# Tail sums of squares added on Pool before TensorE's sums, and x and modulation weights stored by piece and partition

## The edit

In the tail, ScalarE now writes its eight squares into a ring of four bf16 buffers. Pool adds the squares 0 to 3 into one bf16 sum and 4 to 6 into another, by five additions per segment with an f32 accumulator between; TensorE sums these two and the eighth square, three matmuls in place of eight. In the loads, the host stores x and the modulation weights by piece of 512 columns and by partition, so that a partition's 8 rows of 2 KB in DRAM become one run of 16 KB; the query and key-value columns become a tensor of their own with a run of 14 KB per partition instead of 8 rows of 1792 B. Two loads of x that cut it otherwise follow: the one of 128 rows by 1024 tokens now takes two rows of 2 KB per partition instead of one of 4 KB, and the one of the halo is two loads instead of one. The other columns of w_in are addressed without those taken out.

```diff
-    pieces = [(("ada", i), [([8, 512], 0, cols(adaw, 512 * i, 512 * i + 512))]) for i in range(4, 12)]
+    pieces = [(("ada", i), [([8, 512], 0, adaw[i].rearrange("p (kc n) -> p kc n", kc=8))]) for i in range(4, 12)]
...
-    xo_d = din("xo", [D, T])
-    xs_d = din("xs", [D, T])
+    xo_d = din("xo", [4, 128, 8 * 512])
+    xs_d = din("xs", [4, 128, 8 * 512])
...
-    adaw_d = din("ada_w", [D, 6 * D])
+    adaw_d = din("ada_w", [12, 128, 8 * 512])
...
-    win_d = din("win2", [D, 3776])
+    wkvx_d = din("wkvx", [128, 8 * (QC + KVC)])
+    win_d = din("win2", [D, 3776 - QC - KVC])
...
-        sqt = V(AT["sqt"], BF16, 8 * 512, [8, 512])
+        sqt = [V(AT["sqt"] + i * 1024, BF16, 512) for i in range(4)]
+        sqacc = V(AT["sqt"] + 4096, F32, 512)
+        sqh = [V(AT["sqt"] + 6144 + i * 1024, BF16, 512) for i in range(2)]
...
+        def tail_before(which, q):
+            if q >= 1:
+                return which, q - 1
+            return None if which == "mix" else ("mix", 3)
...
             def tail_ones(q, sg, pb):
                 w = sg[q][1]
-                for kc in range(8):
-                    pe.wait_ge(sem["sq_tail"], at("sq_tail", "mlp" if sg is tail_segs else "mix", q, kc))
-                    ins = mm(PS(pb)[:, 0:w], ones_bf, sqt[:, kc, 0:w], kc == 0, kc == 7)
-                ins.then_inc(sem["sum_tail"], tick("sum_tail", "mlp" if sg is tail_segs else "mix", q))
+                which = "mlp" if sg is tail_segs else "mix"
+                for hf in range(2):
+                    pe.wait_ge(sem["sq_add"], at("sq_add", which, q, (3, 6)[hf]))
+                    mm(PS(pb)[:, 0:w], ones_bf, sqh[hf][:, 0:w], hf == 0, False)
+                pe.wait_ge(sem["sq_tail"], at("sq_tail", which, q, 7))
+                mm(PS(pb)[:, 0:w], ones_bf, sqt[3][:, 0:w], False, True).then_inc(
+                    sem["sum_tail"], tick("sum_tail", which, q))
...
-                if which == "mlp" or q >= 1:
-                    prev = ("mix", q - 1) if which == "mix" else (("mlp", q - 1) if q >= 1 else ("mix", 3))
+                prev = tail_before(which, q)
+                if m >= 4:
+                    act.wait_ge(sem["sq_add"], at("sq_add", which, q, (1, 1, 2, 3)[m - 4]))
+                elif prev and m == 3:
                     act.wait_ge(sem["sum_tail"], at("sum_tail", *prev))
-                act.activation(out=sqt[:, m, 0:w], in_=x1[:, m, c0:c0 + w], func=AF.Square).then_inc(
+                elif prev:
+                    act.wait_ge(sem["sq_add"], at("sq_add", *prev, (5, 5, 6)[m]))
+                act.activation(out=sqt[m % 4][:, 0:w], in_=x1[:, m, c0:c0 + w], func=AF.Square).then_inc(
                     sem["sq_tail"], tick("sq_tail", which, q, m))
...
-                src = (xo_d if own else xs_d).rearrange("(kc p) n -> p kc n", p=128)[:, :, 512 * g:512 * g + 512]
+                src = (xo_d if own else xs_d)[g].rearrange("p (kc n) -> p kc n", kc=8)
...
-                src = adaw_d.rearrange("(kc p) n -> p kc n", p=128)[:, :, 512 * i:512 * i + 512]
+                src = adaw_d[i].rearrange("p (kc n) -> p kc n", kc=8)
...
+            def sq_add(which, q, m, w):
+                prev = tail_before(which, q)
+                pool.wait_ge(sem["sq_tail"], at("sq_tail", which, q, m))
+                if m in (1, 5):
+                    a = sqt[m - 1 - 4 * (m // 4)]
+                    if m == 1 and prev:
+                        pool.wait_ge(sem["sq_add"], at("sq_add", *prev, 6))
+                    elif m == 5:
+                        pool.wait_ge(sem["sq_add"], at("sq_add", which, q, 3))
+                else:
+                    a = sqacc
+                    pool.wait_ge(sem["sq_add"], at("sq_add", which, q, m - 1))
+                if m == 3 and prev:
+                    pool.wait_ge(sem["sum_tail"], at("sum_tail", *prev))
+                out = sqh[0] if m == 3 else sqh[1] if m == 6 else sqacc
+                pool.tensor_tensor(out=out[:, 0:w], in0=a[:, 0:w], in1=sqt[m % 4][:, 0:w], op=ALU.add).then_inc(
+                    sem["sq_add"], tick("sq_add", which, q, m))
+
+            for q in range(4):
+                for m in (1, 2, 3, 5, 6):
+                    sq_add("mix", q, m, 512)
             pool.wait_ge(sem["x1"], at("x1", 31))
...
+            for q in range(5):
+                for m in (1, 2, 3, 5, 6):
+                    sq_add("mlp", q, m, tail_segs[q][1])
...
-            load("wkvx", wkvxf, win_d.rearrange("(kc p) n -> p kc n", p=128)[:, :, 0:QC + KVC])
+            load("wkvx", wkvxf, wkvx_d.rearrange("p (kc n) -> p kc n", kc=8))
...
-                sp.dma_start(out=xf[n % 2], in_=xo_d[128 * kc:128 * kc + 128, 1024 * hc:1024 * hc + 1024]).then_inc(
+                sp.dma_start(out=xf[n % 2].rearrange("p (g n) -> p g n", g=2),
+                             in_=xo_d[2 * hc:2 * hc + 2, :, 512 * kc:512 * kc + 512].rearrange("g p n -> p g n")).then_inc(
...
-                             in_=xo_d.rearrange("(kc p) n -> p kc n", p=128)[:, :, 512 * g:512 * g + 512]).then_inc(
+                             in_=xo_d[g].rearrange("p (kc n) -> p kc n", kc=8)).then_inc(
```

More of the change, by code:

```diff
@@ L226, in cols @@
         return w.rearrange("(kc p) n -> p kc n", p=128)[:, :, c0:c1]
-    pieces = [(("ada", i), [([8, 512], 0, cols(adaw, 512 * i, 512 * i + 512))]) for i in range(4, 12)]
-    pieces.append((("qs", 0), [([8, 512], 0, cols(win, 448, 960))]))
-    pieces.append((("kv",), [([8, 256], 0, cols(win, 1472, 1728))]))
-    pieces.append((("qs", 1), [([8, 512], 0, cols(win, 960, 1472))]))
+    pieces = [(("ada", i), [([8, 512], 0, adaw[i].rearrange("p (kc n) -> p kc n", kc=8))]) for i in range(4, 12)]
+    pieces.append((("qs", 0), [([8, 512], 0, cols(win, 0, 512))]))
+    pieces.append((("kv",), [([8, 256], 0, cols(win, 1024, 1280))]))
+    pieces.append((("qs", 1), [([8, 512], 0, cols(win, 512, 1024))]))
     for m in range(8):
         pieces.append((("mix", m), [
-            ([8, 128], 0, cols(win, 1728 + 128 * m, 1728 + 128 * m + 128)),
-            ([8, 128], 1024, cols(win, 2752 + 128 * m, 2752 + 128 * m + 128)),
+            ([8, 128], 0, cols(win, 1280 + 128 * m, 1280 + 128 * m + 128)),
+            ([8, 128], 1024, cols(win, 2304 + 128 * m, 2304 + 128 * m + 128)),
             ([8, 128], 2048, cols(woswa, 128 * m, 128 * m + 128)),
@@ L1880, in ho_load @@
                 kc, hc = n // 2, n % 2
-                sp.dma_start(out=xf[n % 2], in_=xo_d[128 * kc:128 * kc + 128, 1024 * hc:1024 * hc + 1024]).then_inc(
+                sp.dma_start(out=xf[n % 2].rearrange("p (g n) -> p g n", g=2),
+                             in_=xo_d[2 * hc:2 * hc + 2, :, 512 * kc:512 * kc + 512].rearrange("g p n -> p g n")).then_inc(
                     sem["xf%d" % (n % 2)], tick("xf%d" % (n % 2), n, by=16))
             def halo_load(kc):
-                src = xs_d[128 * kc:128 * kc + 128, :].rearrange("p (q a b) -> p q a b", a=2, b=128)[:, :, 0, :]
-                sp.dma_start(out=xh[kc % 2].rearrange("p (q b) -> p q b", b=128), in_=src).then_inc(
-                    sem["xh%d" % (kc % 2)], tick("xh%d" % (kc % 2), kc, by=16))
+                name = "xh%d" % (kc % 2)
+                for q in range(2):
+                    c0 = 512 * kc + 256 * q
+                    sp.dma_start(out=xh[kc % 2].rearrange("p (g q b) -> p q g b", g=4, b=128)[:, q, :, :],
+                                 in_=xs_d[:, :, c0:c0 + 128].rearrange("g p b -> p g b")).then_inc(
+                        sem[name], tick(name, kc, q, by=16))
+                also(name, kc)
             def xre_load(g):
                 sp.dma_start(out=xre[g % 2],
-                             in_=xo_d.rearrange("(kc p) n -> p kc n", p=128)[:, :, 512 * g:512 * g + 512]).then_inc(
+                             in_=xo_d[g].rearrange("p (kc n) -> p kc n", kc=8)).then_inc(
                     sem["xre%d" % (g % 2)], tick("xre%d" % (g % 2), g, by=16))
@@ L1957, in _mask_tiles, with _by_piece @@
     return out
+def _by_piece(a, w):
+    n = a.shape[1] // w
+    return np.ascontiguousarray(a.reshape(8, 128, n, w).transpose(2, 1, 0, 3).reshape(n, 128, 8 * w))
 def _prep_common(inp):
@@ L2004, in _prep_common @@
     common = {
-        "ada_w": np.ascontiguousarray(inp["ada_w"][0], f),
+        "ada_w": _by_piece(np.asarray(inp["ada_w"][0], f), 512),
         "adabT": colT(inp["ada_b"][0], 48),
         "gains": np.ascontiguousarray(gains),
-        "win2": np.ascontiguousarray(win2),
+        "wkvx": _by_piece(win2[:, :448], 448)[0],
+        "win2": np.ascontiguousarray(win2[:, 448:]),
         "wuq": np.ascontiguousarray(wuq),
@@ L2040 @@
         m = dict(common)
-        m["xo"] = np.ascontiguousarray(xT[:, cols[:T]])
-        m["xs"] = np.ascontiguousarray(xT[:, cols[T:]])
+        m["xo"] = _by_piece(xT[:, cols[:T]], 512)
+        m["xs"] = _by_piece(xT[:, cols[T:]], 512)
         m["cT"] = np.ascontiguousarray(c[b].reshape(8, 128).T)
```

## The program it belongs to

```python
def rmsnorm(x, g):
    return x * rsqrt(mean(x * x, axis=-1) + EPS) * g

def modulate(h, shift, scale):
    return h * (1 + scale[:, None, :]) + shift[:, None, :]

mod = silu(c) @ ada_w + ada_b                       # c (4, 1024), ada_w (1024, 6144)
sh1, sc1, ga1, sh2, sc2, ga2 = split(mod, 6)
h = modulate(rmsnorm(x, ln_mix_g), sh1, sc1)        # x (4, 4096, 1024)
q_lat, kv_lat, k_rope, q_s, k_s, v_s, gl_a, gl_b = split(h @ w_in)
y_mla = mla_attention(q_lat, kv_lat, k_rope, ...)
y_swa = swa_attention(q_s, k_s, v_s, ...)
merged = sigmoid(gl_a + b_a) * (y_mla @ w_o_mla) + sigmoid(gl_b + b_b) * (y_swa @ w_o_swa)
x = x + ga1 * (merged @ w_o)
h = modulate(rmsnorm(x, ln_mlp_g), sh2, sc2)
u = square(relu(h @ w_ff1))                         # w_ff1 (1024, 4096)
x = x + ga2 * (u @ w_ff2)
return rmsnorm(x, ln_final_g)
```

## Where the time went without the edit

| | us |
|---|---|
| median of 3 runs | 1298.97 (1298.56 to 1300.16) |
| profiled execution | 1299.12, span 1297.5 |
| TensorE busy | 1206.5 (93% of the span) |
| VectorE busy | 676.5 (52%) |
| ScalarE busy | 633.7 (49%) |
| Pool busy | 221.1 (17%) |
| chain of work that ended last | TensorE 83%, VectorE 6%, issue 5%, DMA 4% |

### Its profile

How to read it: one execution, slowest core, us unless ns; L and a number is a source line. 1 busy time by engine, 2 the same in 40 slices (tenths; PEclk the granted TensorE clock), 3 DMA queues, 4 the chain that set the end, 5 groups by cost and what they waited for, 6 DMA issues and landing times.

```text
span 1297.5 us, 19906 instructions; the slowest of 8 cores (1293.6 to 1297.5 us)
## 1 busy us (share of the span) xinstructions
PE 1206.5 (93%) x6578; PEld 563.9 (43%) x6578; DVE 676.5 (52%) x985; ACT 633.7 (49%) x747; POOL 221.1 (17%) x181
## 2 busy tenths in 40 slices
PE   0589998999999999999999999999999999999997
PEld 0234444444444463333444444444444444444445
DVE  3279556556566327998322225654434443444367
ACT  1378877788788716998322225751023013103333
POOL 3131456120037101010533220100000000000000
PEclk9799999999999999999999999999999999999999
DMA  9993964140247203330638325195041223000015
GB/s 167 205 164 53 181 150 97 34 65 2 34 72 139 35 1 29 29 30 1 58 30 121 97 33 137 38 158 91 1 65 33 33 39 60 1 1 1 1 74 188
DMA packets 97505, 89.11 MB, mean 69 GB/s; under 512 B 37200, under 2 KB 83072, under 8 KB 97280
## 3 DMA queue, kind: packets, MB, share of 16 engines
q0 software_dynamic: 72640, 51.03, 29.8%
q1 hardware_dynamic: 24768, 36.81, 9.4%
HBM read 127.02 MB, written 8.41 MB: 104 GB/s over the span
## 4 chain that ended last, share of the span: by engine, by line
PE 83%; DVE 6%; issue 5%; DMA 4%; ACT 1%; POOL 0%; DVEq 0%; another core or an unknown queue 0%; ACTq 0%; POOLq 0%
PE psb L474 83%; DMA arena<-ada_w 4%; DVE arena L1011 1%; DVE arena L1143 1%; DVE arena L1008 1%; DVE arena L1218 1%; DVE arena L1217 1%; DVE arena L1145 0%; DVE arena L1014 0%; ACT arena L1540 0%; DVE arena L1224 0%; POOL arena L1721 0%; ACT arena L1428 0%; ACT arena L1582 0%
## 5 line engine op out<-in xcount | busy, mean ns | idle before, releaser
L474 PE MATMUL psb<-arena 128*128 128x512 bf16 (+5 forms) x6578 | 1206.5, 348 | 83.8 <-DMA arena<-ada_w 33.8
L474 PEld LDWEIGHTS psb<-arena 128*128 128x128 bf16 (+2 forms) x6578 | 563.9, 99 | 726.2 <-issue 185.3
L1540 ACT ACTIVATE arena<-psb 128x1536 bf16<-128x1536 f32 (+1 forms) x182 | 255.9, 1449 | 56.7 <-PE psb L474 54.5
L1011 DVE TENSOR_TENSOR arena<-arena 128x512 bf16<-128x512 f32 (+3 forms) x225 | 164.2, 730 | 142.9 <-ACT arena L1679 130.4
L1679 ACT ACTIVATE arena<-psb 128x512 f32<-128x512 f32 x128 | 76.4, 597 | 300.6 <-PE psb L474 298.8
L1011 DVE TENSOR_TENSOR arena<-psb,arena 128x512 f32<-128x512 f32 (+3 forms) x196 | 125.1, 655 | 177.7 <-PE psb L474 171.7
L1008 DVE SCALAR_TENSOR_TENSOR arena<-psb,arena 128x512 f32<-128x512 f32 (+1 forms) x168 | 121.9, 726 | 134.5 <-PE psb L474 133.9
L1625 ACT ACTIVATE arena<-psb,arena 128x512 f32<-128x512 f32 x48 | 33.0, 687 | 113.9 <-PE psb L474 113.9
L1636 ACT ACTIVATE arena<-arena 128x512 bf16<-128x512 f32 (+1 forms) x72 | 41.6, 580 | 53.2 <-DVE arena L1008 53.2
L1817 POOL TENSOR_TENSOR arena<-arena 128x512 bf16<-128x512 f32 x32 | 40.4, 1265 | 150.7 <-DVE arena L1011 150.7
L1597 ACT ACTIVATE arena<-psb 128x1024 bf16<-128x1024 f32 x64 | 62.0, 1021 | 7.9 <-PE psb L474 7.9
(11 more groups left out here) (70 smaller groups left out, 358.4 us busy)
## 6 DMA issues: line engine op xcount, KB each, us to landing
arena<-w_ff POOLq DMA_DIRECT2D x16, 1024.0 KB, 14.5
arena<-ada_w POOLq DMA_DIRECT2D x12, 1024.0 KB, 18.9
arena<-xo SPq DMA_DIRECT2D x16, 512.0 KB, 6.9
arena<-xo SPq DMA_DIRECT2D x4, 2048.0 KB, 8.2
out<-arena SPq DMA_DIRECT2D x12, 512.0 KB, 2.9
arena<-xo POOLq DMA_DIRECT2D x4, 1024.0 KB, 28.2
arena<-xs POOLq DMA_DIRECT2D x4, 1024.0 KB, 36.6
arena<-xs SPq DMA_DIRECT2D x8, 512.0 KB, 5.6
```

The source lines that it names most:

```text
L474: return pe.matmul(out, lhsT=lhsT, rhs=rhs, start=first, stop=last)
L1011: return dve.tensor_tensor(out=out, in0=in0, in1=in1, op=op)
L1540: act.activation(out=Pt[k % NP][:, 0:512 * nb], in_=psum_all[:, 512 * sb:512 * (sb + nb)], func=AF.Exp, scale=SC_MLA).then_inc(sem["exp"], ...
```

## On the chip

Run time went up by 1.1%.

The changed kernel takes 1313.91 us in the median against 1298.88 us: 1.0111 times the time before, with a 95% interval of 1.0091 to 1.0131. It is about 15 us slower, and lies 19 us above the upper end of the predicted range. Each kernel ran four times here; one run of the changed kernel (1490.39 us) fell in a slow state, with one die at a granted clock of 0.84 to 0.86 for 0.99, and is left out of the ratio.

A forecast was written before the change was run, and what follows sets the result against it. TensorE was taken to bound the output projection and MLP, and its wait for modulation weights the start. 1298.97 - 7.2 (sums of squares) - 1 (loads) = about 1290.8 us, range 1284.5 to 1294.5.

The forecast's parts named there:

- Rows eight times longer gain about 1 us: Loads at the start: longer rows for x and weights were counted as 1 us less, with room for several.
- the transfers are limited by bytes: Loads at the start: transfer time follows bytes, not rows, at 112 ns per KB in both head and MLP.
- its rival: Start: long rows in Pool's queue hold back small tables, key-value weights or modulation weights; slower had chance 0.03.
- its price, 11 us: Start: a third more than the 33.8 us wait for modulation weights costs 11 us, ending at 1303 us.
- The modulation weights bound the start: Start: TensorE waits 33.8 us for modulation weights, so faster loads would show.
- Three matmuls for eight save 1.09 us per wide sum: Output projection and MLP: five fewer 512-wide matmuls of 0.217 us save 1.09 us per sum; six sums give 6.5 us.
- 2.9 us more from the last stretch: MLP's end: wide sums save 1.09 us each, but the third only 0.7 us; the two 256-wide sums give nothing.
- Pool's additions would fit into the time of the tiles: Tail: five adds of 1.27 us, 6.3 us per segment, against 13.9 us of matmuls; the eighth square skips Pool.

## Review

### Why the prediction was wrong

**The main cause.** The loads stored by piece and partition make Pool's packets eight times longer, and the DMA engines serve Pool's and SyncE's queues packet for packet. From 15 to 47 us the two queues moved 719 and 721 packets, but 5.24 and 0.21 MB; every row of a small table on SyncE's queue cost a turn of 0.8 us. The key-value columns stand behind these tables and landed at 59.1 us instead of 29.6 us, so TensorE's first projection started at 60.2 us instead of 35.1 us, and the merge 19.3 us late. With the same storage but packets of 2 KB (64 B of padding behind each row) the kernel took 1294.6 us, and with all loads as before and only the squares changed 1294.1 us, against 1313.9 us with the change and 1298.9 us before.

**Rows eight times longer gain about 1 us: wrong, and this is the step that failed.** In place of the gain they started the first projection 25.0 us and the merge 19.3 us later. The argument that the transfers are limited by bytes was nearly right: a Pool packet took 112 ns for 1.01 KB before and 718 ns for 7.4 KB after, some 12% less for a KB, and TensorE's first modulation weights came at 14.5 instead of 16.1 us. But it looked at one queue only. The prediction named the right mechanism as its rival, tables and key-value columns held back by Pool's long rows, and gave it almost no weight: 3% for any slower outcome, and its price, 11 us, was taken from the modulation weights. The trace before already had the price: there a table of 128 rows of 16 or 96 bytes took 1.4 us, 0.18 us a row, while a Pool packet took 0.11 us. At 112 ns per KB a packet of 8 KB takes 0.9 us, and by the code 36 rows per engine of tables behind the positions and 8 of the key-value columns stand in SyncE's queue: over 40 turns, some 35 to 40 us.

**The modulation weights bound the start: no longer true once the turns changed.** Before, TensorE waited 33.8 us for them. With the change the first projection waits for the key-value columns while later pieces land meanwhile; of 25 us of delay there 5.7 us were won back before the merge.

**The order of SyncE's loads is not the cure.** With the key-value columns moved ahead of the tables they landed at 12.8 us, and yet the kernel took 1309.5 us: now the positions landed at 30.4 instead of 17.3 us, VectorE's work on them held back the modulation terms, and the projection started at 45.8 us. What stands behind in SyncE's queue loses, whatever it is. Nor was it the long runs of the key-value columns: read in their old place in rows of 1792 B, they landed 8 us later still, and the kernel took 1320.0 us.

**Three matmuls for eight save 1.09 us per wide sum: right in the output projection.** From the merge to the last second matmul of the MLP, four sums long, the kernel gained 4.4 us, which is 4 x 1.09.

**2.9 us more from the last stretch, the second matmul of the MLP's last quarter: wrong, it lost 0.4 us on core 4.** Reckoned from the start of the stretch, the sum of each segment is ready when ScalarE begins the factor of the norm (its timeline on core 4, third to fifth sum; before, then after):

```profile
1271.71 0.69 ACT L1647 ACTIVATE arena<-psb,arena 128x512 f32<-128x512 f32 x1 [1.05 <-PE psb L474]
1280.84 0.47 ACT L1647 ACTIVATE arena<-psb,arena 128x256 f32<-128x256 f32 x1 [0.57 <-PE psb L474]
1288.96 0.47 ACT L1647 ACTIVATE arena<-psb,arena 128x256 f32<-128x256 f32 x1 [0.57 <-PE psb L474]
```

```profile
1284.13 0.69 ACT L1663 ACTIVATE arena<-psb,arena 128x512 f32<-128x512 f32 x1 [0.67 <-PE psb L483]
1293.92 0.47 ACT L1663 ACTIVATE arena<-psb,arena 128x256 f32<-128x256 f32 x1 [0.57 <-PE psb L483]
1304.18 0.47 ACT L1663 ACTIVATE arena<-psb,arena 128x256 f32<-128x256 f32 x1 [1.05 <-PE psb L483]
```

The stretch starts at 1223.91 us before and at 1238.81 after, so the changed kernel is ahead by 2.48 us at the third sum, 1.82 us at the fourth, and 0.32 us behind at the fifth. The saving was made, and the two segments of 256 tokens took it back. Two causes are shown. VectorE's final multiplications, which read two inputs from SBUF, took 0.93 us instead of 0.743 while Pool added; with the same additions made on Pool and used by nobody they took 0.92 us and the stretch 1.0 us more in the mean of the eight cores (72.8 to 73.5 instead of 72.0 to 72.2 us). And TensorE, with less to do, now waits 2.25 us at a stretch for the fourth sum, where it waited 0.16 and 0.79 us before, and on six of the eight cores the granted clock falls right after. The windows of the changed kernel, core 4 (stretch, its length, busy us and instructions of TensorE, its weight loads, VectorE, ScalarE and Pool; then the granted clock, the DMA share and GB/s):

```profile
1291.00:1293.30 2.30, 0.07 (x1) 0.01 (x1) 2.30 (x5) 0.78 (x2) 1.34 (x2) 1.00 0.71 222
1293.30:1296.00 2.70, 2.68 (x14) 1.96 (x15) 1.91 (x5) 1.36 (x4) 0.00 (x0) 0.58 0.76 288
```

and core 3 of the same execution, where it holds:

```profile
1293.63 6.68 PE L483 MATMUL psb<-arena 128*128 128x256 bf16 x59 [2.24 <-POOL arena L1854]
```

The last segment's matmuls take 8.35 us on core 4 and 6.68 us on core 3. From the start of the stretch to the end the two cores with the full clock take 70.8 and 70.7 us, the six others 72.1 to 72.5: the clock costs about 1.6 us, and by these two cores the stretch would have gained 1.3 us without it. The other kernels with these additions agree: over the five traces nine of 40 cores kept the full clock there and took 70.7 to 71.1 us, the other 31 took 71.9 to 72.6. That Pool's additions would fit into the time of the tiles was right (five of 1.16 us in 13.9 us); that they would therefore be free was not. Pool's own latency is little of TensorE's 2.25 us wait. On core 4 the last instructions that the fourth sum needs, Pool's second addition of squares 4 to 6 and ScalarE's eighth square, are these:

```profile
1292.51 0.67 POOL L1854 TENSOR_TENSOR arena<-arena 128x256 bf16<-128x256 f32 x1 [0.67 <-ACT arena L1652]
...
1292.93 0.42 ACT L1652 ACTIVATE arena<-arena 128x256 bf16<-128x256 f32 x1 [0.63 <-DVE arena L1020]
```

Pool ends at 1293.18 us and the square, which waited for VectorE, at 1293.35, so TensorE would have waited nearly as long had Pool's sum been there earlier. At the fifth sum Pool ends 0.35 us after the eighth square (1303.49 and 1303.14 us); there its latency does cost.

### What to carry to other kernels

Before making one queue's rows longer, count what waits in the other queues of the same engines: each of their rows pays one turn of the longer packet, so many small rows ahead of a critical load multiply it. Bytes per second of the bulk load tell little of this; rows per engine times the time of a foreign packet do. And work moved to Pool must be priced on VectorE, whose multiplications of two wide inputs in SBUF took 919 for 743 ns beside it, and as waiting on TensorE, which ran its next matmuls at a lower clock on six of eight cores after a wait of 2.25 us.

### What the runs showed of the hardware

While both have work, the two DMA queues share the engines by packets and not by bytes: 719 to 721 packets with 5.24 to 0.21 MB, and 608 to 608 packets with 4.39 to 0.57 MB with the key-value columns moved ahead (15 to 44 us). Eight rows of 2 KB that lie end to end in DRAM, landed as 8 KB of bf16, are one packet: over the whole kernel Pool's queue moves 54720 packets instead of 72640, which is 7 fewer for each of 128 partitions in 20 loads. In the head a packet took about 718 ns, and a table of 128 rows of 16 to 96 bytes took 6.4 us behind such packets.

VectorE slows beside Pool only in some instructions: 919 for 743 ns with both wide inputs in SBUF, 750 for 751 ns with one in PSUM. The Trainium skill, page "SBUF — State Buffer", section "Who interferes with whom", says that a VectorE instruction with two SBUF inputs contends with a GpSimd instruction that reads SBUF, since its second input comes through the shared interface; both numbers agree.

After an idle stretch of 2.25 us at the end of the kernel the granted clock was 0.50 to 0.77 of 2.4 GHz over the next 2.7 us on six cores (0.58 on core 4), while on two others an idle stretch of the same length left it at 1.00. The lowest, 0.50 on core 0, is the level of 1.2 GHz; the others are means that lie between the two levels.
